# Gate and up projections of two row chunks by seven half products (Strassen), hidden rows through DRAM

## The edit

The chunks become 352, 340 and 340 rows. For the second and third, gate and up are taken together as a 2x2 block product: the rows of A are gate and up features, its columns the two halves of the 1024 inputs; the columns of B are the two chunks. Seven half products (K of 512, 12 matmuls each) replace eight. GpSimd forms the four sums of weight blocks, VectorE (once for each layer) four sums of x blocks, and VectorE puts the products together from four PSUM banks. The first chunk keeps its ordinary products. The 22 tiles are worked in units: 13 that do the first chunk alone ("c"), 9 that do the first chunk and the pair from one load of the weights ("f"), 13 that do the pair alone ("q"). The gated rows are stored to DRAM and read back in the down stage, where ScalarE and VectorE split them. The down stage works K-outer: one item holds two K tiles by four output tiles, and four PSUM banks fill together; the second half of the last chunk keeps the old order. ScalarE computes the pair's first tap; the low half of the hidden rows moves from GpSimd to VectorE.

```diff
+PARTS = ((0, 352), (352, 340), (692, 340))
+NQ = PARTS[1][1]
...
+A11, A12, A21, A22, S2, S1, S3, S4 = range(8)
+T2, T3, T1, T4, B11, B21, B22 = range(7)
+TURN_ORDER = (T1, T3, T2, T4)
+LOW_DVE, LOW_POOL = (T2, T3), (T4, T1)
+P_BANKS = 4
...
+PRODUCTS = ((A11, B11), (S2, T2), (S3, T3), (S1, T1), (A12, B21), (A22, T4), (S4, B22))
+UNITS = [("c", m) for m in range(FIRST_UNITS)] + [("q", m) for m in range(FIRST_UNITS)]
+for i in range(FT - FIRST_UNITS):
+    UNITS.insert(FIRST_UNITS + i * (FT + 1) // (FT - FIRST_UNITS), ("f", FIRST_UNITS + i))
...
+def trunk_items(layer):
+    items = [("o", c, m, 0) for c in range(NCH) for m in range(KT)]
+    for n, (kind, m) in enumerate(UNITS):
+        if kind != "q":
+            items += [("g", n, m, 0), ("u", n, m, 0)]
+        if kind != "c":
+            items += [("P", n, m, i) for i in range(len(PRODUCTS))]
     for c in range(NCH):
-        slots += [(kind, c, m, j) for m in range(FT) for j, kind in enumerate("gu")]
-        slots += [("d", c, m, j) for m in range(KT) for j in range(len(DOWN_PIECES))]
+        items += [("k", c, 0, kp) for kp in range(KP)]
+        if c < NCH - 1:
+            items += [("k", c, 1, kp) for kp in range(KP)]
+        else:
+            items += [("d", c, m, j) for m in range(KT // 2, KT) for j in range(len(DOWN_PIECES))]
     if layer == 0:
-        slots += [("p", 0, i, 0) for i in range(len(AHEAD))]
-    return slots
+        items += [("p", 0, i, 0) for i in range(len(AHEAD))]
+    return items
...
         @block.gpsimd
+            def sum_blocks(n):
+                r = TURN[n]
+                def add(operand, in0, in1, op):
+                    k = len(SUM_OPS) * r + SUM_OPS.index(operand)
+                    if r > 0:
+                        pool.wait_ge(s_wlo, lows((PAIRED[r - 1], operand)))
+                    if operand in (S2, S4):
+                        pool.wait_ge(s_sum, k - (1 if operand == S2 else 2))
+                        pool.wait_ge(s_sum, k)
+                    pool.tensor_tensor(sum_at[operand], in0, in1, op).then_inc(s_sum, 1)
+                for j in range(2):
+                    pool.wait_ge(w_in[(2 * n + j) % 4], arrived[n, j])
+                if r == 0:
+                    pool.wait_ge(s_blk, O_ITEMS)
+                a11, a12, a21, a22 = (raw_of(n, x) for x in (A11, A12, A21, A22))
+                add(S1, a21, a22, ALU.add)
+                add(S2, sum_at[S1], a11, ALU.subtract)
+                add(S3, a11, a21, ALU.subtract)
+                add(S4, a12, sum_at[S2], ALU.subtract)
...
         @block.vector
+            def split_operand(n, operand):
+                dve.wait_ge(s_whi, lows((n, operand)))
+                src = sum_at[operand] if operand in sum_at else raw_of(n, operand)
+                dve.tensor_tensor(operand_lo(operand), src, f32(operand_hi(operand)), ALU.subtract).then_inc(s_wlo, 1)
...
+            def turn_x():
+                z1, z2 = z[1], z[0]
+                k = KT // 2
+                dve.wait_ge(s_ln, 4 * NCH)
+                dve.tensor_tensor(turn_at[T1], z2[:, 0:k, 0:NQ], z1[:, 0:k, 0:NQ], ALU.subtract).then_inc(s_tadd, 1)
+                dve.wait_ge(s_tadd, 1)
+                dve.tensor_tensor(turn_at[T3], z2[:, k:KT, 0:NQ], z2[:, 0:k, 0:NQ], ALU.subtract).then_inc(s_tadd, 1)
+                dve.wait_ge(s_tadd, 2)
+                dve.tensor_tensor(turn_at[T2], z2[:, k:KT, 0:NQ], turn_at[T1], ALU.subtract).then_inc(s_tadd, 1)
+                dve.wait_ge(s_tadd, 3)
+                dve.tensor_tensor(turn_at[T4], z1[:, k:KT, 0:NQ], turn_at[T2], ALU.subtract).then_inc(s_tadd, 1)
...
+            def hidden_low(c, kt):
+                i, n = FT * c + kt, PARTS[c][1]
+                dve.wait_ge(s_hhi, i + 1)
+                dve.tensor_tensor(hidden(1, kt, n), small[:, i % 4, 0:n], f32(hidden(0, kt, n)), ALU.subtract).then_inc(s_hlo, 1)
...
+            def pair_parts(b, n, i):
+                r = TURN[n]
+                bank = pair_bank(r, i)[:, 0:NQ]
+                g, u = g_pair[r % 2], u_pair[r % 2]
+                dve.wait_ge(s_blk, b)
+                if i == 1:
+                    dve.wait_ge(s_p1, r + 1)
+                    dve.tensor_tensor(u_both, p_one, bank, ALU.add).then_inc(s_u2, 1)
+                if i == 2:
+                    dve.wait_ge(s_u2, r + 1)
+                    dve.tensor_tensor(u_part, u_both, bank, ALU.add).then_inc(s_t, 1)
+                if i == 3:
+                    dve.tensor_tensor(p_three, u_both, bank, ALU.add).then_inc(s_w, 1)
+                    dve.wait_ge(s_t, r + 1)
+                    need(dve, s_pmul, r - 1)
+                    dve.tensor_tensor(u[:, NQ:WQ], u_part, bank, ALU.add).then_inc(s_c22, 1)
+                if i == 4:
+                    need(dve, s_psave, r - 1)
+                    need(dve, s_pconv, r - 1)
+                    dve.tensor_tensor(g[:, 2:2 + NQ], p_one, bank, ALU.add).then_inc(s_c11, 1)
+                if i == 5:
+                    dve.tensor_tensor(u[:, 0:NQ], u_part, bank, ALU.add).then_inc(s_c21, 1)
+                if i == 6:
+                    dve.wait_ge(s_w, r + 1)
+                    dve.tensor_tensor(g[:, 2 + NQ:2 + WQ], p_three, bank, ALU.add).then_inc(s_c12, 1)
+            def pair_convolve(r, m):
+                k, g, a = WQ - NS, g_pair[r % 2], h_pair[r % 2]
+                dve.wait_ge(s_hist, r + 1)
+                dve.wait_ge(s_ptap, r + 1)
+                dve.scalar_tensor_tensor(out=a[:, k:WQ], in0=g[:, 2 + k:2 + WQ], scalar=tap(m, 2), in1=state[:, m, 0, :],
+                                         op0=ALU.mult, op1=ALU.add)
+                dve.scalar_tensor_tensor(out=a[:, 0:k], in0=g[:, 1:1 + k], scalar=tap(m, 1), in1=a[:, 0:k], op0=ALU.mult,
+                                         op1=ALU.add).then_inc(s_pcv, 1)
+                dve.wait_ge(s_pcv, r + 1)
+                dve.scalar_tensor_tensor(out=a[:, 0:k], in0=g[:, 2:2 + k], scalar=tap(m, 2), in1=a[:, 0:k], op0=ALU.mult,
+                                         op1=ALU.add).then_inc(s_pconv, 1)
+            def pair_gate(r):
+                dve.wait_ge(s_psilu, r + 1)
+                dve.wait_ge(s_c22, r + 1)
+                dve.wait_ge(s_c21, r + 1)
+                dve.tensor_tensor(h_pair[r % 2], h_pair[r % 2], u_pair[r % 2], ALU.mult).then_inc(s_pmul, 1)
...
         @block.tensor
+            def pair_product(n, i):
+                r = TURN[n]
+                operand, what = PRODUCTS[i]
+                pe.wait_ge(s_wlo, lows((n, operand)))
+                if r == 0 and what in LOW_DVE:
+                    pe.wait_ge(s_tlo, LOW_DVE.index(what) + 1)
+                if r == 0 and what in LOW_POOL:
+                    pe.wait_ge(s_tlo_pool, LOW_POOL.index(what) + 1)
+                if r == 0 and i == 0:
+                    pe.wait_ge(s_ln, 4 * NCH)
+                    pe.wait_ge(s_z, KT * NCH)
+                pair_bank_free(pe, r, i)
+                for kt in range(KT // 2):
+                    cols = slice(kt * P, (kt + 1) * P)
+                    xh, xl = moving(what, kt)
+                    last = product(pe, pair_bank(r, i)[:, 0:NQ], operand_hi(operand)[:, cols], operand_lo(operand)[:, cols], xh, xl,
+                                   kt == 0, kt == KT // 2 - 1)
+                last.then_inc(s_blk, 1)
...
+            def down_wide(b, c, half, kp):
+                e, n = b - DOWN[0], PARTS[c][1]
+                r = down_slot(e)
+                pe.wait_ge(s_wlo, lows(("d", e)))
+                if half == 0:
+                    pe.wait_ge(s_hlo, FT * c + 2 * kp + 2)
+                for k in range(2):
+                    kt = 2 * kp + k
+                    for i in range(4):
+                        if kt == 0:
+                            down_bank_free(c, 4 * half + i)
+                        cols = slice((4 * k + i) * P, (4 * k + i + 1) * P)
+                        last = product(pe, banks[4 * half + i][:, 0:n], w_hi[:, r, cols], w_lo[:, r, cols], hidden(0, kt, n),
+                                       hidden(1, kt, n), kt == 0, kt == FT - 1)
+                last.then_inc(s_blk, 1)
...
         @block.sync
+            def store_pair(r):
+                sp.wait_ge(s_pmul, r + 1)
+                off, m = PARTS[1][0], UNITS[PAIRED[r]][1]
+                sp.dma_start(dram["h_scr"][m][:, off:off + WQ], h_pair[r % 2]).then_inc(q_out[r % 2], 16)
+            def load_hidden(c, kt):
+                i, (off, n) = FT * c + kt, PARTS[c]
+                if i == 0:
+                    sp.wait_ge(s_save, FT)
+                if kt == 0 and c < 2:
+                    for x in range(2):
+                        sp.wait_ge((h_out, q_out)[c][x], 16 * (FT // 2))
+                need(sp, s_hlo, i - 3)
+                sp.dma_start(small[:, i % 4, 0:n], dram["h_scr"][kt][:, off:off + n]).then_inc(h_in[i % 4], 16)
...
```

More of the change, by code:

```diff
@@ new lines, with unit_start, unit_uses @@
+ITEMS = trunk_items(0)
+AT = {item: i for i, item in enumerate(ITEMS)}
+O_ITEMS = NCH * KT
```

(195 more changed lines are left out.)

612 lines of the change are left out of this document (370 added, 242 removed).

## What the kernel has to compute

```python
def conv_ffn(x, prev, w_up, conv_w, conv_b, w_down):
    T = x.shape[1]
    gu = x @ w_up
    g, u = gu[..., :D_FF], gu[..., D_FF:]
    gfull = jnp.concatenate([prev.astype(g.dtype), g], axis=1)
    gc = conv_b + sum(conv_w[j] * gfull[:, j:j + T] for j in range(CONV_W))
    return (jax.nn.silu(gc) * u) @ w_down, gfull[:, T:]

# in the loop over the two layers:
#   h = mixer(x);  x = layer_norm(ALPHA * x + h);  x = layer_norm(ALPHA * x + conv_ffn(x))
```

## The kernel as it stood

| | before |
|---|---|
| time, median of 3 | 3092.35 us (3090.02 to 3092.74) |
| span of the profiled execution | 3094.2 us |
| TensorE matmul busy | 3035.8 us (98%), 21115 matmuls |
| VectorE busy | 1764.0 us (57%) |
| ScalarE busy | 1500.2 us (48%) |
| GpSimd busy | 1050.3 us (34%) |

### One profiled run, no edit

How to read it: one execution, slowest core, us unless ns; L and a number is a source line. 1 busy time by engine, 2 the same in 40 slices (tenths; PEclk the granted TensorE clock), 3 DMA queues, 4 the chain that set the end, 5 groups by cost and what they waited for, 6 DMA issues and landing times. The chain is left out here.

```text
span 3094.2 us, 55049 instructions
## 1 busy us (share of the span) xinstructions
PE 3035.8 (98%) x21115; PEld 2923.0 (94%) x21115; DVE 1764.0 (57%) x3604; ACT 1500.2 (48%) x3199; POOL 1050.3 (34%) x1077
## 2 busy tenths in 40 slices
PE   8999999999999989999999999999899999999998
PEld 7999999999999969999999999989799999999997
DVE  3234343343434467776675486479777766655765
ACT  4554554555455544444453354357755444533543
POOL 4344343434444414331232132154243313221322
PEclk9999999999999989999999999999999999999999
DMA  6776777677677364444444444411244444444443
GB/s 239 275 253 228 267 265 241 237 269 274 215 265 268 134 227 166 132 141 135 136 136 141 136 137 151 140 51 53 84 146 136 137 134 139 155 137 137 164 150 106
DMA packets 131460, 536.51 MB, mean 173 GB/s; under 512 B 24016, under 2 KB 45920, under 8 KB 128368
## 3 DMA queue, kind: packets, MB, share of 16 engines
q1 hardware_dynamic: 130688, 532.21, 50.3%
q10 hardware_dynamic: 288, 0.52, 0.0%
q0 software_dynamic: 224, 0.26, 0.0%
HBM read 494.70 MB, written 215.41 MB: 230 GB/s over the span
## 5 line engine op out<-in xcount | busy, mean ns | idle before, releaser
L1455 ACT CAST w_hi<-raw 128x1024 fp32r<-128x1024 f32 (+1 forms) x456 | 468.4, 1027 | 869.4 <-PE bank L104 829.8
L102 PE MATMUL bank<-x_hi,w_hi 128*128 128x352 f32 (+1 forms) x2208 | 711.4, 322 | 3.5 <-DVE w_lo L1676 2.1
L103 PE MATMUL bank<-x_lo,w_hi 128*128 128x352 f32 (+1 forms) x2208 | 705.8, 320 | 0.0
L104 PE MATMUL bank<-x_hi,w_lo 128*128 128x352 f32 (+1 forms) x2208 | 702.5, 318 | 0.0
L1676 DVE TENSOR_TENSOR w_lo<-raw,w_hi 128x1024 fp32r<-128x1024 f32 (+1 forms) x456 | 558.9, 1228 | 216.5 <-ACT w_hi L1455 215.5
L102 PE MATMUL a_gemm<-x_hi,a_w_hi 128*128 128x352 f32 (+1 forms) x1728 | 560.6, 324 | 11.3 <-DVE x_lo L718 11.3
L103 PE MATMUL a_gemm<-x_lo,a_w_hi 128*128 128x352 f32 (+1 forms) x1728 | 553.4, 320 | 0.0
L104 PE MATMUL a_gemm<-x_hi,a_w_lo 128*128 128x352 f32 (+1 forms) x1728 | 551.2, 319 | 0.0
L102 PEld LDWEIGHTS bank<-x_hi,w_hi 128*128 128x128 f32 x2208 | 414.8, 188 | 6.2 <-DVE w_lo L1676 2.9
L103 PEld LDWEIGHTS bank<-x_lo,w_hi 128*128 128x128 f32 x2208 | 415.3, 188 | 1.4
L104 PEld LDWEIGHTS bank<-x_hi,w_lo 128*128 128x128 f32 x2208 | 415.0, 188 | 0.0
(11 more groups left out here) (303 smaller groups left out, 5552.7 us busy)
## 6 DMA issues: line engine op xcount, KB each, us to landing
raw<-w_up SPq DMA_DIRECT2D x264, 512.0 KB, 3.5
roll<-cache SPq DMA_DIRECT2D x128, 1023.5 KB
raw<-w_down SPq DMA_DIRECT2D x96, 512.0 KB, 3.4
raw<-w_a SPq DMA_DIRECT2D x72, 512.0 KB, 3.7
roll<-cache SPq DMA_DIRECT2D x16, 2044.0 KB
raw<-w_o SPq DMA_DIRECT2D x48, 512.0 KB, 3.6
raw<-w_down SPq DMA_DIRECT2D x48, 384.0 KB, 3.0
vT<-a_vt SPq DMA_DIRECT2D x24, 516.0 KB, 6.2
```

The lines of the kernel that those rows point to most:

```text
L102: pe.matmul(out, w_hi, x_hi, start=first, stop=False)
L103: pe.matmul(out, w_hi, x_lo, start=False, stop=False)
L104: return pe.matmul(out, w_lo, x_hi, start=False, stop=last)
L1455: act.copy(w_hi[:, b % RING, cols], raw[:, b % RING, cols]).then_inc(s_whi, 1)
```

## Forecast, written ahead of the run

TensorE was taken to bound the trunk, so time goes by the number of matmuls: 3092 us, less 81 for matmuls saved, plus 26 for pair-only units and 5 at stage edges, gives 3042 us, range 3012 to 3078.

## On the chip

Slower: a run takes 2.6% more time than it did.

The changed kernel takes 3172.43 us (3171.54 to 3178.07, 4 runs) where the kernel before took 3092.51 us on the same chip: a ratio of 1.026 (1.025 to 1.028), 80 us slower. The profiled execution has a span of 3170.0 us.

What follows compares the result with a forecast made beforehand.

Steps and rivals of the forecast that it cites:

- a chance of 0.06 for slower: Pair-only units: VectorE's pair takes 17 us or more beside GpSimd, 4 us over TensorE's in 26 units; near 3120 us.
- 81 us of matmuls saved: Gate and up of chunks two and three: 327 us per layer falls to 286 us by 1848 matmuls, 81 us in all.
- 12.5 us of VectorE work for a pair of 13.0 us of matmuls: Each pair: VectorE's splits, combinations, taps and gate take 12.5 us, beside 84 matmuls of 155 ns on TensorE, 13.0 us.
- 1 us lost in each of 26 units that do a pair alone: The 13 pair-only units of each layer leave VectorE no room: about 1 us lost in each, 26 us in all.
- the stretching of VectorE's operations beside GpSimd: VectorE's operations lengthen while GpSimd works: the 704-wide split took 1.58 us, the 656-wide scaling 0.84.
- 5 us at the stage edges: At the edges of the stages, a further 5 us lost in the whole kernel.
- keep their matmuls: First chunk, down stage and projections have the same matmuls as before; no loss was entered for them beyond the stage edges.

## Looking back

### Why the prediction was wrong: the pairs were sized right, the norms beside the first chunk were left out

The prediction was 3042 us (3012 to 3078) with a chance of 0.06 for slower; the kernel takes 3172 us, 80 us more than before. Its sum was 3092 us, less 81 for the matmuls saved, plus 26 for pairs that VectorE holds up, plus 5 at the stage edges. It has no term for the first chunk.

**Main cause.** The norms of chunks two and three were crowded beside the first chunk. The 13 tiles that work the first chunk alone take 152 us in each layer where their 624 matmuls take 101 us: 102 us lost in two layers, more than the whole 80 us by which the kernel became slower. Pairing chunks two and three makes the first norm of both, and four sums of x, a condition for the first pair, so all of it runs beside these 26 items (an item is one weight block, 24 matmuls); before, the norm steps stood two blocks apart, now 0.8 items. VectorE has 111.5 us of work there. Three runs show that this is the cause. VectorE's share of the norms and sums cut to 8 columns took the kernel from 3172 to 3123 us (stretch 152 to 130 and 126 us). The same norm work at twice the distance, in a variant that works all 22 tiles of the first chunk ahead of the pairs, took it from 3232.6 to 3197.6 us (stretch 227 to 210 us). In that variant with the norms as dense as in the change, the 15 items with no norm beside them took 3.9 us each, no loss. How the loss comes about is in part read from the trace and not tested apart: VectorE, ScalarE and TensorE work through fixed lists, in which a norm step waits for another engine and everything behind it waits too. For its weight splits VectorE waited 31.6 us for ScalarE in this stretch (1.6 us in the up stage of before), and ScalarE 24.5 us for VectorE's scaled rows (7.9).

**Where the loss isn't.** The trace names the gating that frees the single bank of the up product (23.4 us). With two banks for each product the kernel took 3173.3 us, and the same 23.5 us stood under the weight split. With a third slot of weight operands as well it took 3166.0 us. Where an engine works through a fixed list and is late with all of it, a named wait tells which engine is late, not which of its results to hurry.

**The clock added to it.** In the first-chunk stretch TensorE's clock was granted at half (1.2 of 2.4 GHz) for 27 us in layer 0 and 41 us in layer 1, after waits of several us, as one of 4.99 us for the fold of a variance, and for 0 us in the same stretch before. Some 80 and 110 matmuls started about 290 instead of 160 ns apart, some 10 and 14 us of the 51 us in each layer. It follows from the waits, and is no cause of its own. The Trainium skill (TensorE: Matmul & The Clock Gate, Part 1) names these two states and says that activity releases the throttle; the trace agrees, with only these two levels in it and the clock back at full while the matmuls ran on.

**81 us of matmuls saved.** Right: 528 fewer, and those of 340 columns start 155 ns apart inside an item, as estimated.

**12.5 us of VectorE work for a pair of 13.0 us of matmuls, and 1 us lost in each of 26 units that do a pair alone.** Right in sum, in part by luck: the mixed and pair units take 63 us less than the same work before, where 81 - 26 = 55 was forecast. Per layer these units lose 14 us over their matmuls, 28 in all for 26; the matmuls gave some 9 us more than the 81, since the up stages of chunks two and three took 333 and 330 us before, not 327. It goes otherwise in detail: the pair of a mixed unit takes 13.0 us, the pair-only unit after it 13.4, a second pair-only unit in a row 14.8 us, and the last one 17.1 us. In a row of 22 nearly all take 14.8 us, with VectorE busy 130.5 of 150 us (12.9 us for a pair) and waiting for ScalarE's high half for most of the rest. The mixed order of the units earns its place. The prediction read the stretching of VectorE's operations beside GpSimd from two different operations, a split and a scaling; the runs show it on one and the same operation, in the last section.

**5 us at the stage edges.** Too small: the down stage lost 30 us in two layers. In its new order, with four output tiles growing side by side in four banks, it needs the norm's two banks back after 11 items, so the norm steps stand one item apart where they stood two blocks apart. With VectorE's part of those norms on 8 columns the down stage of chunk two fell from 88.6 to 82.8 us, its matmul time, and the kernel by 19 us. The other 11 us were not taken apart.

**The step that failed.** The prediction worked out VectorE's load for the pairs only; of the first chunk, the down stage and the projections it said that they "keep their matmuls", and so put the first chunk's loss at nothing. The runs show 102 us there. It kept its matmuls, but its share of everything else changed: before, one of these norms stood beside 44 blocks; after, two and the sums of x beside 26. The code shows it in the line that places the norms, `(O_ITEMS, O_ITEMS + 10)[stage - 1] + int(0.8 * at)` for `(26, 66)[stage - 1] + int(2 * at)`, and the trace of before had the prices (1650 to 2050 us, the operations of one norm: count, busy us, mean ns of one):

```profile
L1820 DVE TENSOR_TENSOR x_lo<-rows,x_hi 128x704 fp32r<-128x704 f32 x4 | 6.3, 1576 | 0.0
L1814 DVE TENSOR_TENSOR rows<-rows 128x704 f32<-128x704 f32 x4 | 4.9, 1231 | 0.0
L1744 DVE TENSOR_TENSOR rows<-rows,bank 128x704 f32<-128x704 f32 x4 | 3.5, 880 | 0.0
L1754 DVE TENSOR_TENSOR t_sums<-t_sums,t_sq 128x704 f32<-128x704 f32 x3 | 2.7, 886 | 0.0
```

That is 17.4 us of VectorE for each norm by these lines alone, and the stretch that hides them shrank from 170.9 us of matmuls to 101 us.

**Left open.** With VectorE's share of the norms and sums on 8 columns, 29 and 25 us of the first-chunk loss remain in the two layers. In layer 0 the trace puts 18.1 us of it on TensorE's waits for VectorE, and the clock was still at half for 17 us. It wasn't taken apart further: ScalarE's part of the norms and the splits of the sums of x (2.7 us each on VectorE there, 4.4 us in the changed kernel) were still there. These light norms together with a second bank and a third slot of weight operands weren't tried, nor was a change with the norm steps further apart and the mixed units kept. How much of the loss goes to the amount of VectorE's work and how much to its order is not shown: doubling the distance of the norm steps also halves the norm work beside each matmul.

### What to carry to other kernels

When a change joins two pieces of work into one step, list all that must now be ready before that step and set it, engine by engine, against the matmuls that are left to hide it; here 111.5 us of VectorE's work met 101 us. Auxiliary work that cost nothing at one density (a norm step every two blocks) held TensorE up at two and a half times that, where in-order engines hand work to and fro: the two norms cost 35.8 us in a layer 0.8 items apart and 20.1 us at 1.6. Before adding a buffer for a named wait, ask whether the releasing engine is late for everything: if so, the wait only changes its name.

### What the runs showed of the hardware

VectorE's operations with two SBUF operands stretch when they meet a sum of GpSimd, even tiny ones. From the variant with all 22 tiles of the first chunk ahead of the pairs and the norm steps 1.6 items apart, in order of time:

```profile
1563.06 1.86 POOL L1949 TENSOR_TENSOR t_overlay<-raw 128x512 f32<-128x512 f32 x1 [2.27 <-DVE w_lo L2035]
1563.67 1.27 DVE L2156 SCALAR_TENSOR_TENSOR rows<-rows,t_taps,t_state 128x8 f32<-128x8 f32 x1
...
1564.87 0.91 DVE L2158 SCALAR_TENSOR_TENSOR rows<-rows,t_taps 128x672 f32<-128x672 f32 x1
1565.09 1.85 POOL L1949 TENSOR_TENSOR t_overlay<-t_overlay,raw 128x512 f32<-128x512 f32 x1 [0.17 <-POOL t_overlay L1949]
...
1565.81 1.84 DVE L2161 SCALAR_TENSOR_TENSOR rows<-rows,t_taps 128x672 f32<-128x672 f32 x1
```

The tap over 8 columns takes 1.27 us and ends with GpSimd's sum (1564.94 and 1564.92 us); before the change it took 0.22 us. In the changed kernel it took 0.22 us in all 20 pairs where GpSimd was idle and 1.25 to 1.28 us in all 24 where a sum of GpSimd was running; the second tap over 672 columns took 0.92 us in the same 20 and 1.83 us in the same 24. The tap over 672 columns takes 0.91 us when it starts in GpSimd's pause, and its twin 1.84 us when GpSimd's next sum is already running. The Trainium skill (SBUF — State Buffer, Who interferes with whom) says that a VectorE instruction with two SBUF inputs contends with a GpSimd instruction that reads SBUF, over a port pair that is locked exclusively; this trace agrees, the 8-column tap ending with the sum that it met. For a 340-column sum with one operand in PSUM the duration stayed at 0.50 us in the changed kernel and in this variant, also where it started while GpSimd was at work, as one of these sums (L2138) did in 42 of its 44 cases in each.
